# Output projection in two row halves: each 128-row product becomes two 64-row products, of neighbouring chunks, in turns

## The chip, the cores and the metric

The kernel runs on one core of a Trainium2 chip. The metric is the device time of one execution in microseconds (us). TensorE (PE in the rows) multiplies; a product is a weight load (LDWEIGHTS, shown as the engine PEld) and a MATMUL that streams columns through the loaded weights and adds into a PSUM bank. VectorE is DVE, ScalarE is ACT, GpSimd is POOL, SyncE (SP) issues DMAs.

## The reference, cut to what matters

One step of a streaming encoder: two layers over 576 tokens (512 prompt, 64 sample), model width 1024. In each layer a gated feed-forward block (ffn1), an input projection, three kinds of mixers side by side (latent attention, sliding-window attention, a gated recurrence), the output projection, a second feed-forward block (ffn2) and a gated embedding.

```python
def layer_forward(x, p_i, pos, past, w, lb):
    h = x + 0.5 * swiglu(rmsnorm(x, w['ffn1_norm']), w['ffn1_up'], w['ffn1_down'])
    a = rmsnorm(h, w['mix_norm']) @ w['w_in']
    ...
    h = h + jnp.concatenate([o_mla, o_swa, o_hg], axis=-1) @ w['w_out']
    h = h + 0.5 * swiglu(rmsnorm(h, w['ffn2_norm']), w['ffn2_up'], w['ffn2_down'])
    gate = jax.nn.sigmoid(rmsnorm(h, w['ple_norm']) @ w['ple_gate'])
    h = h + gate * (p_i @ w['ple_proj'])
```

The change is in the line with `w_out`: a product of 576 x 1024 by 1024 x 1024.

## The kernel before, in words

All activations are held transposed: 128 features on the partitions, 576 tokens along the free axis, eight such tiles (`KD`) for the 1024 features. A weight array comes in chunks: one chunk holds all that makes 128 output features, eight blocks of 128 x 128. Every chunk is loaded by SP into one of two raw slots (line 465), rounded by ACT into `w_hi` (`split_hi`, line 534), and the rest is put by DVE into `w_lo` (`split_lo`, line 796), both in one of four slots (`W_SLOTS`). ACT and DVE work three chunks ahead (`AHEAD`); before ACT overwrites a slot it waits for `made`, the semaphore that PE raises when a chunk is done.

`dense` (lines 1332 to 1345) multiplies one chunk. For each of eight k tiles it makes three products (weights hi by data hi, hi by lo, lo by hi), each in two halves of 288 tokens, which go to the two banks of the chunk's PSUM slot: 48 MATMULs a chunk, each with 128 rows (the contraction), 128 columns of weights and 288 moving columns. There are four PSUM slots of two banks, used in turns; `ready` waits until the weights are split and the slot was drained.

The output projection (lines 1679 to 1692) does eight chunks `out0` to `out7`, one after the other. Its data are `hid_hi` and `hid_lo`, the mixers' outputs; k goes in the order 3, 4, 5, 6, 7, 0, 1, 2, and in the first chunk `split` waits for the mixers' tiles, the last pair's (k = 2) only before the last k. After every chunk DVE adds the PSUM slot to `h` (line 1212) and raises `drained`; ACT and DVE make `xg_hi` and `xg_lo` of that tile for ffn2 (lines 545, 820), and POOL squares it and adds it up for the norm (lines 1258 to 1263). Then PE starts ffn2, whose first chunk waits for `xg_ready` tile by tile; the norm's sum (`norm`, line 1353) stands after its second chunk.

Row halves are in the kernel before in two places. `by_half` (lines 1471 to 1485) does the recurrence's 64-row products: the products of rows 0 to 63 and those of rows 64 to 127 are issued in turns, for different PSUM banks, in two steps; between these it waits for a semaphore that the last product of the first step raises, because the halves exchange banks. `scores` (lines 1587 to 1599) does 64-row products of both halves for the sliding-window attention. Both are in plain f32, where one product is recorded as two LDWEIGHTS and two MATMULs. `dense` is in fp32r, with one record each. `by_itself` (line 446) is an increment of a semaphore that nobody reads, an instruction of its own that can carry a wait.

Of the kernel before, what the change touches and what calls it, by code (L numbers as in the profile page):

```python
# [30 lines left out]
P = 128  # L31
# [3 lines left out]
HALF = TOK // 2  # L35
KD = D_MODEL // P
# [8 lines left out]
W_SLOTS, RAW_SLOTS, AHEAD = 4, 2, 3  # L45
# [25 lines left out]
def plan():  # L71

    chunks, uses, last_use = {}, {}, []

    def use(name):
        uses[name] = len(uses)

    def chunk(name, *made):
        chunks[name] = len(chunks)
        for m in made or (name,):  # L80
            use(m)
        last_use.append(len(uses) - 1)

    def ffn(f):
        for g, pairs in enumerate(FF_GROUPS):
            for q in range(2 * pairs):
                chunk(f"{f}.{g}.up{q}")
                if g == 0 and q == 1:
                    use(f"{f}.norm")
            for m in range(KD):  # L90
                chunk(f"{f}.{g}.down{m}")

    ffn("ffn1")
    for name in W_IN:
        if name == "spare":
            chunks[name] = len(chunks)
            last_use.append(len(uses) - 1)
            continue
        chunk(name)
        if name == "f1":  # L100
            use("mix.norm")
        if name == "cq1":
            use("ckv.norm")
        if name == "swk":
            use("kr.sum")
            use("cq.norm")
        if name == "g0":
            use("swv.turn")
    for m in range(KD):
        chunk(f"out{m}")  # L110
    ffn("ffn2")
    for half in range(2):
        chunk(f"proj{half}", *(f"proj{half}.{m}" for m in range(4)))
        for m in range(4):
            chunk(f"gate{4 * half + m}")
            if half == 0 and m == 0:
                use("ple.norm")
    assert len(chunks) % W_SLOTS == 0
    return chunks, uses, last_use


CH, US, LAST = plan()
# [74 lines left out]
def hybrid_step(nc, x_t, p_t, w_all, uq, ukv, par_d, logits_d, cos_sin, ident_d, ones_d, head_ones_d, comb_d,  # L197
# [3 lines left out]
    with ctx:  # L201
# [4 lines left out]
        def place(name, shape, dt=F32, at=None):  # L206
            size = int(np.prod(shape[1:])) * (1 if dt == U8 else 4)
            offset = top[0] if at is None else at
            if at is None:
                top[0] += -(-size // 32) * 32  # L210
            return nc.alloc_sbuf_tensor_at(name, shape, dt, offset=offset)
# [8 lines left out]
        hid_hi = place("hid_hi", [P, KD, TOK], F32R)  # L220
        hid_lo_at = top[0]
        hid_lo = place("hid_lo", [P, KD, TOK], F32R)
        w_raw = place("w_raw", [P, RAW_SLOTS, CHUNK_W])
        w_hi = place("w_hi", [P, W_SLOTS, CHUNK_W], F32R)
        w_lo = place("w_lo", [P, W_SLOTS, CHUNK_W], F32R)
# [80 lines left out]
        ps = ctx.enter_context(nc.psum_tensor("ps", [P, 8, 512], F32))  # L306
# [5 lines left out]
        def bank(u):  # L312
            return 2 * (u % (2 if beside_hgrn(u) else 4))

        def beside_hgrn(u):

            return US["ckv"] <= u <= US["swq2"]
# [22 lines left out]
        def ev(name, per, seed=0):  # L340
            return Event(ctx, nc, name, per, seed)
# [4 lines left out]
        made = ev("made", N_US, 8)  # L346
# [63 lines left out]
        att_lo = ev("att_lo", PAIRS)  # L410
        sample_half = ev("sample_half", 3)

        p_split = ev("p_split", 1)
        p_ready = ev("p_ready", 1)
        sig_done = ev("sig_done", 8)
# [30 lines left out]
        def by_itself(engine):  # L446


            engine.sem_inc(passed.sem, 1)
# [869 lines left out]
        def _(pe):  # L1319
# [4 lines left out]
            def ready(layer, n, u, more=0):  # L1324

                pe.wait_ge(wlo_ready.sem, wlo_ready.at(layer, n + 1, more * 4))
                free(layer, u, more)

            def free(layer, u, more=0):

                slots = 2 if beside_hgrn(u) else 4
                pe.wait_ge(drained.sem, drained.at(layer, u + 1 - slots, more * 4))

            def dense(n, u, src_hi, src_lo, kts, w_at=lambda k: k * P, wait=None):

                s = n % W_SLOTS
                for k in kts:
                    if wait is not None:
                        wait(k)
                    wh, wl = (w[:, s, w_at(k):w_at(k) + P] for w in (w_hi, w_lo))  # L1340
                    for i, (w, m) in enumerate(((wh, src_hi), (wh, src_lo), (wl, src_hi))):
                        for c in range(2):
                            ins = pe.matmul(ps[:, bank(u) + c, 0:HALF], w, m[:, k, c * HALF:(c + 1) * HALF],  # L1343
                                            start=(k == kts[0] and i == 0), stop=(k == kts[-1] and i == 2))
                return ins

            def norm(layer, use, acc_count):

                u = US[use]
                free(layer, u)  # L1350
                pe.wait_ge(acc_done.sem, acc_count)
                for c in range(2):
                    ins = pe.matmul(ps[:, bank(u) + c, 0:HALF], ones[:, :], acc[:, c * HALF:(c + 1) * HALF],
                                    start=True, stop=True)
                ins.then_inc(made.sem, 1)
# [3 lines left out]
            def xg_wait(count):  # L1359
                return lambda k: pe.wait_ge(xg_ready.sem, count + k)  # L1360
# [32 lines left out]
            def mixer_inputs(L):  # L1393
                for name in W_IN:
# [9 lines left out]
                    if name == "f1":  # L1404
                        norm(L, "mix.norm", L * 32 + 16)
# [250 lines left out]
            def attention(L):  # L1656
                scores(L, 2)
                turn(L, 0)
                for u in range(UNITS):
                    opens = opens_mla_pair(u + 3) or u == MEAN_SQUARES  # L1660
                    if opens and u + 1 < UNITS:
                        turn(L, u + 1)
                    if u == MEAN_SQUARES:
                        mean_squares(L)
                    if opens_mla_pair(u + 3):
                        project(L, unit(u + 3)[1])
                    if u + 3 < UNITS:
                        scores(L, u + 3)
                    if not opens and u + 1 < UNITS:
                        turn(L, u + 1)  # L1670
                    weigh(L, u)

            pe.wait_ge(const_in.sem, 16 * 9)
            with pe.Fori(0, DEPTH) as L:
                ffn(L, "ffn1")
                mixer_inputs(L)
                attention(L)

                mixed = (3, 4, 5, 6, 7, 0, 1, 2)
                assert US["out0"] % 4 != 2  # L1680

                def split(k):
                    if k == mixed[0]:
                        pe.wait_ge(att_lo.sem, att_lo.at(L, PAIRS - 1))
                        pe.wait_ge(O_lo.sem, O_lo.at(L, 1))
                    if k == mixed[-1]:
                        pe.wait_ge(att_lo.sem, att_lo.at(L, PAIRS))

                for m in range(KD):
                    ready(L, CH[f"out{m}"], US[f"out{m}"])  # L1690
                    dense(CH[f"out{m}"], US[f"out{m}"], hid_hi, hid_lo, mixed,
                          wait=split if m == 0 else None).then_inc(made.sem, 1)
                ffn(L, "ffn2")
                pe.wait_ge(p_ready.sem, p_ready.at(L, 1))
                for half in range(2):
                    n = CH[f"proj{half}"]
                    for m in range(4):
                        u = US[f"proj{half}.{m}"]
                        ready(L, n, u)
                        dense(n, u, p_hi, p_lo, (0, 1), lambda k, m=m: (2 * m + k) * P).then_inc(made.sem, 1)  # L1700
                    for m in range(4 * half, 4 * half + 4):
                        u = US[f"gate{m}"]
                        ready(L, CH[f"gate{m}"], u)
                        last = PAD_US if m == KD - 1 else 0
                        dense(CH[f"gate{m}"], u, xg_hi, xg_lo, KT,
                              wait=xg_wait(L * 32 + 25) if m == 0 else None).then_inc(made.sem, 1 + last)
                        if m == 0:
                            norm(L, "ple.norm", L * 32 + 32)
            pe.wait_ge(acc_done.sem, DEPTH * 32 + 8)
            pe.wait_ge(drained.sem, DEPTH * N_US + 1)  # L1710
            for c in range(2):
                ins = pe.matmul(ps[:, c, 0:HALF], ones[:, :], acc[:, c * HALF:(c + 1) * HALF],
                                start=True, stop=True)
# [159 lines left out]
```

## Time and profile before

| | |
|---|---|
| median of 3 runs | 2558.93 us (2558.86 to 2560.74) |
| profiled execution, its own time | 2559.2 us |
| its span, first to last instruction | 2557.4 us |
| mean granted TensorE clock | 0.985 |
| MATMULs (and LDWEIGHTS) | 19186 each |
| DMA | 196.00 MB, mean 77 GB/s |

Times in the rows are us from the span's start unless marked ns. Matmuls overlap: the time of one (mean ns) is longer than the distance between two. The second layer's output projection runs from 1994.1 to 2045.3 us.

### The profile page before, as it was taken

Reading aid. Unit: us, or ns where it says so; the run is one execution under the profiler, and the core shown is the slowest. Engines: PE = TensorE matmul, PEld = TensorE weight load, DVE = VectorE, ACT = ScalarE, POOL = GpSimd, SP = SyncE. Lnnn points to the kernel's source line nnn. Section 1 sums busy time; section 2 is a strip of 40 time slices with the busy share of each in tenths; the row PEclk is TensorE's granted clock in tenths of the full one; section 3 lists DMA queues with packets and bytes.
Section 4 is the critical chain, followed back from the end, with each engine's and each line's share of the span. In section 5 each row is a group of like instructions: output and inputs, shape, how many; then the busy total and the mean of one; then the engine's idle time right before and its main releaser. Section 6 shows DMA issues by size and latency. Waiting matters only on the chain. (4 is left out here: it accounts for less than half of the span.)

```text
span 2557.4 us, 48070 instructions
## 1 busy us (share of the span) xinstructions
PE 2459.9 (96%) x19186; PEld 2384.1 (93%) x19186; DVE 1233.3 (48%) x1613; ACT 773.0 (30%) x1111; POOL 297.8 (12%) x211
## 2 busy tenths in 40 slices
PE   5999999998899999999999999999989999999996
PEld 5999999987689999999999999999857999999996
DVE  6434334775535434335654343458645354343466
ACT  3212223433543212223232221235245332221232
POOL 3000003101122000004300000040011400000043
PEclk9999999998999999999999999999989999999998
DMA  3322222211012222222223222232110222222222
GB/s 131 113 85 79 86 79 94 85 57 47 1 34 83 82 83 82 83 83 99 83 68 120 74 82 90 74 99 75 51 30 1 67 78 87 77 82 82 82 90 87
DMA packets 58569, 196.00 MB, mean 77 GB/s; under 512 B 8944, under 2 KB 11248, under 8 KB 58296
## 3 DMA queue, kind: packets, MB, share of 16 engines
q1 hardware_dynamic: 56848, 190.70, 22.7%
q10 hardware_dynamic: 1584, 3.37, 0.4%
q8 instruction: 98, 1.61, 0.3%
q14 instruction: 39, 0.32, 0.0%
HBM read 190.16 MB, written 3.88 MB: 76 GB/s over the span
## 5 line engine op out<-in xcount | busy, mean ns | idle before, releaser
L1343 PE MATMUL ps<-xg_hi,w_hi 128*128 128x288 f32 x3616 | 780.4, 297 | 32.4 <-DVE w_lo L796 28.3
L1343 PE MATMUL ps<-xg_lo,w_hi 128*128 128x288 f32 x3616 | 775.5, 296 | 0.0
L1343 PE MATMUL ps<-xg_hi,w_lo 128*128 128x288 f32 x3616 | 775.4, 296 | 0.0
L1343 PEld LDWEIGHTS ps<-xg_hi,w_hi 128*128 128x128 f32 x3616 | 584.2, 189 | 35.3 <-issue 28.3
L1343 PEld LDWEIGHTS ps<-xg_lo,w_hi 128*128 128x128 f32 x3616 | 584.2, 189 | 0.0
L1343 PEld LDWEIGHTS ps<-xg_hi,w_lo 128*128 128x128 f32 x3616 | 584.0, 189 | 0.0
L796 DVE TENSOR_TENSOR w_lo<-w_raw,w_hi 128x1024 fp32r<-128x1024 f32 x347 | 437.3, 1261 | 242.1 <-ACT w_hi L534 237.7
L534 ACT ACTIVATE w_hi<-w_raw 128x1024 fp32r<-128x1024 f32 x347 | 364.0, 1050 | 424.1 <-PE ps L1343 410.9
L1343 PE MATMUL ps<-hid_hi,w_hi 128*128 128x288 f32 x1664 | 356.6, 296 | 0.0
L1343 PE MATMUL ps<-hid_lo,w_hi 128*128 128x288 f32 x1664 | 356.2, 296 | 0.0
L1343 PE MATMUL ps<-hid_hi,w_lo 128*128 128x288 f32 x1664 | 356.2, 296 | 0.0
L1343 PEld LDWEIGHTS ps<-hid_hi,w_hi 128*128 128x128 f32 x1664 | 268.2, 189 | 0.1
L1343 PEld LDWEIGHTS ps<-hid_lo,w_hi 128*128 128x128 f32 x1664 | 268.2, 189 | 0.0
L1343 PEld LDWEIGHTS ps<-hid_hi,w_lo 128*128 128x128 f32 x1664 | 268.2, 189 | 0.0
L890 DVE SCALAR_TENSOR_TENSOR h<-ps,h 128x576 f32 (+1 forms) x96 | 72.7, 758 | 278.7 <-PE ps L1343 278.3
L575 ACT ACTIVATE hid_hi<-val 128x576 f32 (+1 forms) x88 | 60.3, 686 | 479.7 <-DVE val L871 479.7
L1258 POOL TENSOR_TENSOR acc<-h 128x576 f32<-128x576 f32 x9 | 12.0, 1333 | 1619.4 <-DVE h L890 1546.7
L816 DVE TENSOR_TENSOR val<-ps,r 128x576 f32<-128x576 f32 x88 | 66.6, 757 | 217.4 <-PE ps L1343 217.4
L816 DVE TENSOR_TENSOR gate<-ps,r 128x576 f32<-128x576 f32 x104 | 78.7, 757 | 174.0 <-PE ps L1343 172.4
L571 ACT ACTIVATE gate<-gate 128x576 f32<-128x576 f32 x88 | 60.4, 686 | 334.9 <-DVE gate L816 334.9
L1263 POOL TENSOR_TENSOR acc<-acc,sq 128x576 f32<-128x576 f32 x63 | 133.7, 2122 | 4.9
L1261 POOL TENSOR_TENSOR sq<-h 128x576 f32<-128x576 f32 x63 | 104.2, 1654 | 115.1 <-DVE h L1240 46.5
(208 smaller groups left out, 1669.8 us busy)
## 6 DMA issues: line engine op xcount, KB each, us to landing
w_raw<-w_all SPq DMA_DIRECT2D x347, 512.0 KB, 3.4
h<-x_t ACTq DMA_DIRECT2D x1, 2304.0 KB, 9.6
y_t<-y SPq DMA_DIRECT2D x8, 288.0 KB, 2.2
uq_w<-uq SPq DMA_DIRECT2D x2, 768.0 KB, 4.9
p_raw<-p_t SPq DMA_DIRECT2D x2, 576.0 KB, 7.0
ukv_w<-ukv SPq DMA_DIRECT2D x2, 384.0 KB
ckv<-ckv_c SPq DMA_DIRECT2D x2, 256.0 KB, 5.4
ckv_o<-ckv SPq DMA_DIRECT2D x2, 256.0 KB, 2.1
```

Of the source, the lines that this page charges most:

```text
L534: act.activation(w_hi[:, s, :], w_raw[:, n % RAW_SLOTS, :], ACT.Copy).then_inc(whi_ready.sem, 1)
L571: act.activation(gate[:, pr, :], gate[:, pr, :], ACT.Silu).then_inc(silu_done.sem, 1)
L575: act.activation(hid_hi[:, tile + pr + i * 2, :], val[:, pr, :], ACT.Copy) \
L796: dve.tensor_tensor(w_lo[:, s, :], w_raw[:, n % RAW_SLOTS, :], w_hi[:, s, :].bitcast(F32), ALU.subtract).then_inc(wlo_ready.sem, 1)
L816: return dve.tensor_tensor(out, slot(u), halves(r[:, :]), ALU.mult)
L890: dve.scalar_tensor_tensor(halves(h[:, m, :]), slot(v0 + q), 0.5, halves(h[:, m, :]), ALU.mult, ALU.add).then_inc(drained.sem, 1)
L1258: pool.tensor_tensor(acc[:, :], h[:, 0, :], h[:, 0, :], ALU.mult).then_inc(acc_done.sem, 1)
L1261: pool.tensor_tensor(sq[:, :], h[:, t, :], h[:, t, :], ALU.mult).then_inc(sq_done.sem, 1)
L1263: pool.tensor_tensor(acc[:, :], acc[:, :], sq[:, :], ALU.add).then_inc(acc_done.sem, 1)
L1343: ins = pe.matmul(ps[:, bank(u) + c, 0:HALF], w, m[:, k, c * HALF:(c + 1) * HALF], start=(k == kts[0] and i == 0), stop=(k == kts[-1] and ...
```

## The change

The eight chunks become nine stages. In stage s the kernel issues, for every k, i and half c of the tokens, a product of rows 0 to 63 for chunk s (a = 0) and one of rows 64 to 127 for chunk s - 1 (a = 1), each with all 128 weight columns and 288 moving columns. Stage 0 has only the first kind, stage 8 only the second. The upper half of a chunk adds into the banks in which the lower half of that chunk left its sums one stage before; a new semaphore `out_half`, raised by the last lower product of a stage, is waited for at the start of the next. `made` of chunk m is raised at the end of stage m + 1. A `by_itself` stands after the waits of each stage, and after every `split` of stage 0.

```diff
+        out_half = ev("out_half", KD)
...
+            def half_dense(m, a, k, i, c, order):
+
+                s, rows = CH[f"out{m}"] % W_SLOTS, slice(64 * a, 64 * a + 64)
+                w = (w_hi, w_hi, w_lo)[i][rows, s, P * k:P * k + P]
+                x = (hid_hi, hid_lo, hid_hi)[i][rows, k, c * HALF:(c + 1) * HALF]
+                return pe.matmul(ps[:, bank(US[f"out{m}"]) + c, 0:HALF], w, x,
+                                 start=(a == 0 and k == order[0] and i == 0),
+                                 stop=(a == 1 and k == order[-1] and i == 2))
...
-                for m in range(KD):
-                    ready(L, CH[f"out{m}"], US[f"out{m}"])
-                    dense(CH[f"out{m}"], US[f"out{m}"], hid_hi, hid_lo, mixed,
-                          wait=split if m == 0 else None).then_inc(made.sem, 1)
+                for stage in range(KD + 1):
+                    if stage < KD:
+                        ready(L, CH[f"out{stage}"], US[f"out{stage}"])
+                    if stage:
+                        pe.wait_ge(out_half.sem, out_half.at(L, stage))
+                    by_itself(pe)
+                    for k in mixed:
+                        if stage == 0:
+                            split(k)
+                            by_itself(pe)
+                        for i in range(3):
+                            for c in range(2):
+                                for a in range(2):
+                                    if 0 <= stage - a < KD:
+                                        ins = half_dense(stage - a, a, k, i, c, mixed)
+                                        if a == 0 and k == mixed[-1] and i == 2 and c == 1:
+                                            ins.then_inc(out_half.sem, 1)
+                    if stage:
+                        ins.then_inc(made.sem, 1)
```

## Rows read from the trace of the kernel before

**Rows 1.** The page: busy time, share of the span, instructions
```profile
PE 2459.9 (96%) x19186; PEld 2384.1 (93%) x19186; DVE 1233.3 (48%) x1613; ACT 773.0 (30%) x1111; POOL 297.8 (12%) x211
```
**Rows 2.** Chain that ended last, by time: start us, us, what
```profile
1994.14 64.18 PE ps L1343 x480
...
2482.80 51.19 PE ps L1343 x384
```
**Rows 3.** Groups by shape: out<-in, rows*columns, shape xcount | busy us, mean ns | idle before
```profile
L1343 PE MATMUL ps<-hid_hi,w_hi 128*128 128x288 f32 x1664 | 356.6, 296 | 0.0
...
L1603 PE MATMUL ps<-kT,qT 100*128 100x256 f32 x24 | 6.6, 398 | 0.5 <-ACT mv L686 0.5
...
L1353 PE MATMUL ps<-acc,ones 128*128 128x288 f32 x32 | 9.1, 406 | 0.0
...
L1413 PE MATMUL ps<-kr,comb 64*96 64x288 f32 x8 | 2.4, 422 | 2.2 <-DVE c_root L807 2.2
...
L1343 PEld LDWEIGHTS ps<-hid_hi,w_hi 128*128 128x128 f32 x1664 | 268.2, 189 | 0.1
```
**Rows 4.** Busy time by stretch: PE, PEld, DVE, ACT, POOL, granted clock, DMA
```profile
1994.14:2045.33 51.19, 51.19 (x385) 51.19 (x385) 20.21 (x22) 13.68 (x16) 25.52 (x13) 1.00 0.24 79
...
1817.80:1819.20 1.40, 1.28 (x36) 1.18 (x36) 1.40 (x4) 0.00 (x0) 0.00 (x0) 1.00 0.02 6
```
**Rows 5.** Timeline, PE, start of the output projection: start us, us, what
```profile
1994.07 0.53 PE L1343 MATMUL ps<-hid_hi,w_hi 128*128 128x288 f32 x2
...
1995.23 0.42 PE L1343 MATMUL ps<-hid_lo,w_hi 128*128 128x288 f32 x2
```
**Rows 6.** Timeline, two stretches: sliding-window products in row halves, and loads
```profile
602.08 0.39 PE L1599 MATMUL ps<-swk,swq 64*128 64x256 f32 x2
...
602.08 0.60 PE L1599 MATMUL ps<-swk,swq 64*128 64x256 f32 x4
...
601.75 0.52 PEld L1599 LDWEIGHTS ps<-swk,swq 64*128 64x128 f32 x8
```
**Rows 7.** Timeline, PE: lone products of 64 rows, and of 100 rows
```profile
535.96 1.21 PE L1413 MATMUL ps<-kr,comb 64*96 64x288 f32 x4 [1.08 <-DVE c_root L807]
...
665.31 1.10 PE L1603 MATMUL ps<-kT,qT 100*128 100x256 f32 x4 [0.23 <-ACT mv L686]
```
**Rows 8.** Timeline, PE, second step of the recurrence's row halves
```profile
601.06 0.76 PE L1518 MATMUL ps<-eG,kd 64*64 64x64 f32 x18 [0.15 <-PE ps L1518]
```
**Rows 9.** Timeline, PE, from row halves to whole rows
```profile
1809.32 0.53 PE L1518 MATMUL ps<-eG,kd 64*64 64x64 f32 x11
1809.78 0.54 PE L1343 MATMUL ps<-xg_hi,w_hi 128*128 128x288 f32 x2
```
**Rows 10.** Timeline, ACT, end of the output projection
```profile
2046.36 0.78 ACT L545 ACTIVATE xg_hi<-h,par 128x576 fp32r<-128x576 f32 x1 [4.67 <-DVE h L1212]
...
2048.10 1.05 ACT L534 ACTIVATE w_hi<-w_raw 128x1024 fp32r<-128x1024 f32 x1
```
**Rows 11.** Timeline, DVE, the same stretch
```profile
2041.72 1.23 DVE L796 TENSOR_TENSOR w_lo<-w_raw,w_hi 128x1024 fp32r<-128x1024 f32 x1 [1.07 <-ACT w_hi L534]
2045.57 0.76 DVE L1212 TENSOR_TENSOR h<-ps,h 128x576 f32<-128x576 f32 x1 [2.62 <-PE ps L1343]
2046.24 2.43 DVE L820 SCALAR_TENSOR_TENSOR xg_lo<-h,par,xg_hi 128x576 fp32r<-128x576 f32 x2
```
**Rows 12.** Timeline, POOL, and PE's products around them
```profile
2048.13 1.83 POOL L1263 TENSOR_TENSOR acc<-acc,sq 128x576 f32<-128x576 f32 x1
...
2045.37 0.42 PE L1343 MATMUL ps<-xg_hi,w_hi 128*128 128x288 f32 x2
...
2058.16 1.13 PE L1353 MATMUL ps<-acc,ones 128*128 128x288 f32 x4
```
**Rows 13.** Timeline, loads and products of the projection in order
```profile
2004.03 0.43 PE L1343 MATMUL ps<-hid_lo,w_hi 128*128 128x288 f32 x2
2004.16 0.33 PEld L1343 LDWEIGHTS ps<-hid_hi,w_lo 128*128 128x128 f32 x2
```

## The prediction, made before the result was known

> **What bounds the kernel now.** I began with the busy times: TensorE is busy 96% of the span and no other engine more than 48% [rows 1]. Next the chain of waits: it is one unbroken run of TensorE products through the output projection into ffn2 [rows 2], and the group that holds this projection's products has no idle time ahead of it, the one of its loads 0.1 us in all [rows 3]. The table by stretches says the same of the projection alone: 51.19 us, all of it TensorE busy, 384 products of its own (one neighbour is counted with them), clock 1.00, DVE at 20.2, ACT at 13.7, POOL at 25.5 of 51.2 us [rows 4]. So every nanosecond put on TensorE here is a nanosecond of the kernel, and nothing else can give time back.
>
> The distance from product to product is 51.19 / 384 = **133.3 ns** [rows 2]. The stream alone of 288 columns is shorter: the plain f32 products of the norm, two passes at half rate over the same 288 columns, come (1.13 - 0.406) / 3 = 241 ns apart [rows 12, 3], so one pass at full rate is about 120.5 ns. Some 13 ns of each step is not stream. The loads last 189 ns each [rows 3] but lie under the products [rows 13].
>
> **The change, part by part.**
>
> 1. *More products.* 384 whole products a layer become 768 half ones. Stages 1 to 7 hold 48 pairs each, stages 0 and 8 hold 48 halves without a partner. What a half costs and what a pair costs decides everything.
>
> A half has the same 288 moving columns and 128 weight columns; only rows are fewer. Do fewer rows make a product shorter? Four lone f32 records of 64 rows and 288 columns took 1.21 us [rows 7], the four of 128 rows 1.13 [rows 12]. Less the mean length [rows 3] and shared over three steps that is (1.21 - 0.422) / 3 = 0.26 against 0.24 us, and the first of the 64-row ones stands behind a wait with an unhidden load. So half the rows are no cheaper: a lone half costs a whole product's 133.3 ns.
>
> Do two halves run side by side? The sliding-window scores are the nearest rows: 64 rows by 128 columns, both halves in turns, exactly this shape of tile. Two products of 256 columns take 0.39 us together, of which one alone lasts nearly all, and four take 0.60: the second two end 0.21 us after the first two [rows 6]. Whole-height products of 256 columns come (1.10 - 0.398) / 3 = 0.23 us apart [rows 7, 3]. So a pair passes in the time of one. The loads overlap too (eight in 0.52 us where one lasts over 180 ns [rows 6]), and the instruction queue keeps up: the recurrence issues 18 loads and 18 products in 0.76 us with the tail [rows 8], under 45 ns for a load and a product, where a pair here leaves 67.
>
> I therefore take a pair at a whole product's distance, 133.3 ns, plus an estimated 2 ns for the second of the pair (0.21 against 0.23 us leaves little room for more). 14 x 48 = 672 pairs x 2 ns = **+1.3 us**. The bounds: below, 120 ns (a pair that hides all but the stream); above, 267 ns (one after the other), since the rows that show pairs are all in f32 at half rate, and none shows two full-rate streams at once. I stay near the low end because the shape and the pattern of issue are those of the rows.
>
> 2. *One more stage.* Nine stages of 48 steps in place of eight: 2 layers x 48 x 133.3 ns = **+12.8 us**.
>
> 3. *The wait at each stage.* Stages 1 to 8 wait until the last lower product of the stage before has ended. Behind the wait the queue holds all products of the next stage, loads included, so TensorE runs dry. The recurrence has this wait, and the price is visible: 0.15 us from the end of the last product to the start of the next [rows 8]. Added to it is the last product's own length past the usual distance, 296 - 133 = 0.16 us [rows 3], and the first load that nothing hides: the first two products after a wait take 0.53 us, two in mid-stream 0.42, so 0.11 [rows 5]. Together 0.42 us, 8 waits x 2 layers = **+6.7 us**. Bounds: 0.15 x 16 = 2.4 below, 0.6 x 16 = 9.6 above. Who waits for TensorE then is DVE, ACT and POOL, all with slack. The clock stays at 1.00 across two such gaps [rows 4], so it costs nothing more.
>
> 4. *Changing between half and whole rows.* Before, out7 runs into ffn2 without a gap. From a row-half product to a whole one the trace shows: the last half ends at 1809.85, lasts 0.22 and so began at 1809.63; the whole one starts at 1809.78, 0.15 later, where 0.05 would be its stream; and its first pair takes 0.54, not 0.42 [rows 9]. About 0.2 us x 2 = **+0.4 us**. At stage 0 nothing is new: that start comes after a wait already. The `by_itself` increments of stage 0 pass in the queue; at nothing, with at most 0.05 us each, 0.8 in all, above.
>
> 5. *Everything that hangs on `made`.* It is raised one stage later, with the same rhythm, so it shifts with the rest. The weight split is the one with less room: ACT makes chunk m + 3 after the tile of chunk m - 1 is drained, some 0.8 + 0.8 + 1.05 us after the end of stage m now, DVE 1.23 us later [rows 10, 11]. It is needed two stages later, 13 us on; 9 us are left of 16, and no wait arises. PSUM slots: chunk m - 4 was drained three stages ago. At the end, tile 7 reaches `xg_lo` about 3.4 us after out7 (2045.3 to 2048.7) [rows 11], while ffn2's first chunk, begun at 2045.37 [rows 12], comes to k = 7 after 42 x 0.133 = 5.6 us; the squares end at 2050.0 and the norm is at 2058.16 [rows 12]. These distances are the same after the change. SP's raw loads wait for `w_lo`, which has the room just told: nothing.
>
> Sum: 12.8 + 6.7 + 1.3 + 0.4 = **+21.2 us**. The profiled execution took 2559.2 us, 1.8 more than its span and 0.3 above the median of 2558.93, so against the median the forecast is 2558.9 + 21.2 = **2580.1 us**, 0.8% slower.
>
> **Rivals.**
>
> *A. The halves take turns.* If two full-rate streams can't end in PSUM at once, a pair costs two steps. Against it: the f32 pairs. For it: they run at half rate, so two of them together make just one column a cycle, which a single full-rate path would also carry. Price: 672 x 133.3 ns = 89.6 us in place of 1.3, total +109.5, **2668 us**. The Trainium skill speaks on both sides (page "TensorE: Matmul & The Clock Gate"): Part 2, step 4, gives TensorE one write port to PSUM, by which this rival would hold if the port passes one column a cycle; Part 3, "Measured speedup vs the span model", gives 3.07 times for four 32-row tiles of 512 columns, by which the forecast would. No row here tells, since no full-rate products overlap in it. 8%.
>
> *B. Partial overlap.* The 13 ns that are not stream are paid twice, or reads of both halves get into each other's way, and a pair costs 145 to 200 ns. At 160: 672 x 26.7 = 17.9 us, total +37.8, **2597 us**. Against it the 0.21 us a pair [rows 6]. 8%.
>
> *C. Not slower: loads and products fit better in halves.* If the 13 ns over the stream come from loads that wait for the running product on the same rows, then with two row halves one half's load goes in while the other half streams, and every step gets shorter. The point from which this pays: 864 steps x p + 7.1 us = 102.4 us, so p = 110 ns. At 110 ns the time is that of before, **2559 us**. For it: loads of 189 ns are longer than the distance of 133 [rows 3]. Against it: the stream alone is 120 ns; at that floor the sum is 864 x 0.1205 + 7.1 - 102.4 = +8.8 us, 2568. The trace also shows the loads of whole rows begin under a product of the same rows [rows 13]. The Trainium skill (same page, Part 3, "The mechanism") has a rule that would favour the change: a load overlaps with a product in flight only when their row groups differ. Here it doesn't hold as written, since load and product of all 128 rows overlap; if it held, the distance before would be a load plus a stream, not 133 ns. 2% for not slower, 4% for a step near the floor and 2566 to 2573 us.
>
> **How the numbers follow.** The forecast (pairs at 130 to 140 ns, waits 0.3 to 0.55 us, so 2574 to 2588 us) has 78%, rival A 8%, B 8%, C 2% and its weak form 4%. The range of 2569 to 2600 takes in the forecast, half of B and part of the weak form; A and the rest of B stay outside. What a measurement of this kernel can tell from no change is about 0.2%, 5.1 us. Faster by more than that: 1%. Within it: 2%. Slower: 97%, since every case but C is over +8.
>
> **What would show it.** In the profile after, 768 products of 64 rows in each layer; the second layer's projection 51.2 + 10.6 = about 61.8 us long. Step 1: pairs of products that begin within some ns of each other, a pair every 133 to 136 ns; a stage of 6.4 to 6.6 us. Rival A would show stages of 12.8 us for 1 to 7 and 6.4 for 0 and 8. Step 3: eight idle pieces of about 0.15 us on TensorE, each released by its own line, and a first pair that lasts 0.1 us longer. Step 4: a short gap ahead of ffn2's first product. Step 5: no wait of TensorE for `w_lo` or `xg_lo` in or after the projection. I am wrong if stage 1 is not as long as stage 0, if the gaps are over 0.6 us, or if stages 0 and 8, on half the rows, take less than 6.3 us.

## The result, and the profile after

The changed kernel takes **2577.3 us** (median of 4 runs, 2575.8 to 2580.5) against 2558.89 before (4 runs, 2558.76 to 2560.74): ratio 1.0071, 95% interval 1.0058 to 1.0083, so 18.2 us more (14.8 to 21.3). Forecast were 2580.1 us, 21.2 more. The profiled execution took 2578.52 us at a span of 2576.7; its span is 19.3 us longer than the one before, and that is the number the rows below have to give.

The busy times after (compare [rows 1]): 768 products more, the other engines unchanged. In each of the two layers 384 whole products became 768 halves, 384 more a layer.

```profile
PE 2477.2 (96%) x19954; PEld 2397.6 (93%) x19954; DVE 1232.8 (48%) x1613; ACT 772.9 (30%) x1111; POOL 298.1 (12%) x211
```

The chain of waits through the second layer's projection, in order of time (start us, us, what):

```profile
2003.87 6.59 PE ps L1353 x48
...
2010.60 6.65 PE ps L1353 x96
2017.37 6.66 PE ps L1353 x96
...
2051.22 6.65 PE ps L1353 x96
2057.99 6.62 PE ps L1353 x48
2064.61 12.98 PE ps L1344 x96
```

This one view holds most of the answer. A stage of 48 lone halves lasts 6.59 or 6.62 us, a stage of 96 halves in pairs 6.65: the second half of a pair is free. The stages start 6.77 us apart, where 48 steps of 133.3 ns make 6.40: each border costs 0.37 us. The chain is still all TensorE.

The busy time by stretch (PE, PEld, DVE, ACT, POOL, granted clock, DMA), the answer to [rows 4]:

```profile
2003.80:2064.61 60.81, 59.87 (x773) 58.02 (x769) 20.21 (x22) 13.68 (x16) 25.56 (x13) 1.00 0.22 70
```

In the chain above, it is 73.72 us from the projection's first product to the end of ffn2's first 96 (2003.87 to 2077.59); [rows 2] has 64.18 us for the same work: 9.54 us more. Twice that, for two layers, is 19.1 of the 19.3 us. DVE, ACT and POOL do the same in the same time, and the clock stays at 1.00.

How a border and the pairs look, TensorE's timeline:

```profile
2010.03 0.43 PE L1353 MATMUL ps<-hid_hi,w_lo 64*128 64x288 f32 x2
2010.60 0.53 PE L1353 MATMUL ps<-hid_hi,w_hi 64*128 64x288 f32 x4
2010.95 0.45 PE L1353 MATMUL ps<-hid_lo,w_hi 64*128 64x288 f32 x4
2011.21 0.45 PE L1353 MATMUL ps<-hid_hi,w_lo 64*128 64x288 f32 x4
```

Ahead of the wait two lone halves take 0.43 us; after it, four take 0.45, and the next four start 0.26 us later, which is two steps. The last lone product ends at 2010.46, the next begins at 2010.60: 0.14 us of dry engine. The first four take 0.53 us and the next start 0.35 later, not 0.26: 0.09 us more, which I put down to the first load, since no product hides it.

### The profile page after: what moved, and what is told of

The parts are those of the page before. It is cut to its first block and busy times, and to the rows that moved or that the text cites. A ratio compares the mean times of both kernels' runs of the same rounds, so it can differ in the third digit from the quotient of the medians.

```text
span 2576.7 us, 49652 instructions
## 1 busy us (share of the span) xinstructions
PE 2477.2 (96%) x19954; PEld 2397.6 (93%) x19954; DVE 1232.8 (48%) x1613; ACT 772.9 (30%) x1111; POOL 298.1 (12%) x211
## 5 line engine op out<-in xcount | busy, mean ns | idle before, releaser
L1344 PE MATMUL ps<-xg_hi,w_hi 128*128 128x288 f32 x3616 | 780.3, 297 | 32.5 <-DVE w_lo L797 28.4
L1344 PE MATMUL ps<-hid_lo,w_hi 128*128 128x288 f32 x1408 | 301.6, 296 | 0.0
L1344 PE MATMUL ps<-hid_hi,w_lo 128*128 128x288 f32 x1408 | 301.5, 296 | 0.0
L1344 PE MATMUL ps<-hid_hi,w_hi 128*128 128x288 f32 x1408 | 301.4, 296 | 0.0
L1344 PEld LDWEIGHTS ps<-hid_hi,w_hi 128*128 128x128 f32 x1408 | 227.0, 189 | 0.0
L1344 PEld LDWEIGHTS ps<-hid_hi,w_lo 128*128 128x128 f32 x1408 | 227.0, 189 | 0.0
L1344 PEld LDWEIGHTS ps<-hid_lo,w_hi 128*128 128x128 f32 x1408 | 227.0, 189 | 0.0
```

## The experiments

All are edits of the loop over the output projection's chunks alone. The excess is the ratio less one, times the median of the kernel before on the same chip (2556.93 us beside the first four experiments, 2561.17 beside the blocks of 12 and 24, 2558.48 beside the others), with its 95% interval. It is not quite the difference of the medians: for the first run below that is 17.7 us, the excess 14.6. The same kernel varies by more than some of these effects: the 21 runs of the kernel before beside the first four experiments took 2552.60 to 2561.63 us, with a mean granted clock from 0.989 down to 0.984. So small differences are read from the traces, in the stretch around the projection, where the clock is 1.00.

### Waits without a dry engine

```diff
-                for stage in range(KD + 1):
...
+for t in range(8 * KD + 9):
+    if t % 8 == 0 and t < 8 * KD:
+        ready(L, CH[f"out{t // 8}"], US[f"out{t // 8}"])
+        by_itself(pe)
+    if t >= 9 and (t - 9) % 8 == 0:
+        pe.wait_ge(out_half.sem, out_half.at(L, (t - 9) // 8 + 1))
+        by_itself(pe)
...
+                u = t - 9 * a
```

> The upper half lags the lower by nine k steps, not eight, so the last lower product of a chunk ended six steps before its upper half begins and the wait finds it done. My theory (a step of 133.3 ns whether lone or paired, plus 0.37 us for every wait that drains TensorE): 438 steps a layer against 384 of the kernel before, 54 x 0.1333 x 2 = 14.4 us, no gaps, 0.4 us for the change back to whole rows: 2573.7 us, 3.6 below the change. Rival, the stage's price is not the drained queue but the change of banks and chunks: gaps stay and the time is 2577 to 2579 us.

Measured: 2574.62 us, ratio 1.0057 (1.0043 to 1.0071), excess 14.6 us (11.0 to 18.2), where 14.8 was expected. The profiled execution has no border left in its chain, one piece from the first half product to the last:

```profile
1998.11 58.11 PE ps L1353 x768
2056.21 12.69 PE ps L1344 x96
```

58.11 us for 438 steps is 132.7 ns a step. The intervals of this run and of the change overlap in time, so the gain rests on the trace, and it shows more than the 3.6 us expected: to the end of ffn2's first 96 products 70.79 us (1998.11 to 2068.90) against 73.72, which is 2.93 us a layer and 5.9 in both. Eight borders of 0.37 us went and six steps came, 2.2 us a layer. The other 0.8 us have two sources that the timeline shows. The upper half starts about three products ahead of its place (the runs with blocks show more of that). And the last lone halves and ffn2's first 96 whole products come closer together (12.69 us in the second line above, 12.98 in the change). Two starts of ffn2's, 12 products apart, in this run:

```profile
2060.16 0.42 PE L1344 MATMUL ps<-xg_hi,w_hi 128*128 128x288 f32 x2
...
2061.72 0.42 PE L1344 MATMUL ps<-xg_hi,w_hi 128*128 128x288 f32 x2
```

and in the kernel before:

```profile
2050.17 0.42 PE L1343 MATMUL ps<-xg_hi,w_hi 128*128 128x288 f32 x2
...
2051.77 0.42 PE L1343 MATMUL ps<-xg_hi,w_hi 128*128 128x288 f32 x2
```

That is 1.56 us, or 130.0 ns a product, against 1.60 us, or 133.3. The same products can thus come at either distance. What sets it is not shown.

### One more stage of lone halves

```diff
+for run in range(2):
+    for stage in range(5):
+        if stage < 4:
+            ready(L, CH[f"out{4 * run + stage}"], US[f"out{4 * run + stage}"])
...
+                        if 0 <= stage - a < 4:
+                            ins = half_dense(4 * run + stage - a, a, k, i, c, mixed)
```

> Two runs of four chunks each: ten stages a layer, four of them with lone halves in place of two, and the same eight waits. My theory: one more lone stage's worth a layer, 48 x 0.1333 x 2 = 12.8 us above the change, 2590 us. Rival, lone halves cost half a step (half the rows) and the rest of the measured loss is waits: 6.4 us or less above the change, under 2584 us.

Measured: 2590.49 us, ratio 1.0126 (1.0111 to 1.0142), excess 32.2 us (28.4 to 36.3); my theory makes it 31.9. Lone halves cost whole steps; the rival is out. By the trace the excess is 31.0 us: where the last stage of the first run meets the first of the second no wait stands between, and the 96 lone halves take 12.59 us in the chain, 0.2 less than 96 steps of 133.3 ns even with the tail of the last one. The runs with blocks show why.

### No lone halves, the waits kept

```diff
+for m in range(KD):
+    for phase in range(2):
+        if phase:
+            pe.wait_ge(out_half.sem, out_half.at(L, m + 1))
...
+                c, rows = a ^ phase, slice(64 * a, 64 * a + 64)
```

> Both row halves work on the same chunk, one on the first 288 tokens and the other on the last, then they exchange banks after a wait in the middle of the chunk. No lone halves, eight waits a layer. My theory: 384 steps as before, 16 waits x 0.37 = 5.9 us, 0.4 for the change back: 2565.2 us, 6.3 above the kernel before. Rival, pairs themselves cost more than whole products (by 2 ns each or more): over 2567 us.

Measured: 2563.86 us, ratio 1.0027 (1.0018 to 1.0036), excess 6.9 us (4.6 to 9.2), where 6.3 was expected. In the chain a dry piece of 0.14 us stands once a chunk:

```profile
2000.42 6.63 PE ps L1711 x90
2007.06 0.14 issue
2007.19 6.64 PE ps L1711 x93
```

### No lone halves and no dry engine

The same two parts of a chunk (`part(m, phase)` issues one), but the first part of the next chunk is issued before the second part of this one:

```diff
+ready(L, CH["out0"], US["out0"])
+part(0, 0)
+for m in range(KD):
+    if m + 1 < KD:
+        ready(L, CH[f"out{m + 1}"], US[f"out{m + 1}"])
+        part(m + 1, 0)
+    pe.wait_ge(out_half.sem, out_half.at(L, m + 1))
+    part(m, 1)
```

> As the run with exchanged banks, but the first part of the next chunk is issued ahead of the second part of this one, so each wait finds its product done 24 steps ago. No lone halves, no drained queue. My theory: 384 steps of 133.3 ns, 0.4 us for the change back: 2559.3 us, the same as the kernel before within the noise. Rival, a pair costs more than a whole product: 2 ns more would give 2561; rival, it costs less (loads hidden better): at 120.5 ns a step 2549 us.

Measured: 2558.94 us, ratio 1.0002 (0.9993 to 1.0011), excess 0.5 us (-1.8 to 2.8). Everything is in halves, and the time is that of whole rows:

```profile
1996.86 51.07 PE ps L1711 x764
2047.93 12.98 PE ps L1344 x96
```

51.07 us against 51.19 for the same sums before: 384 pairs at 133.0 ns. (The trace has all 768 products; the chain counts 764 of them.) So a pair costs no more than a whole product, and with lone halves and drained queue gone nothing of the loss is left.

### The wait with whole rows

```diff
 for m in range(KD):
     ready(L, CH[f"out{m}"], US[f"out{m}"])
+    if m:
+        pe.wait_ge(made.sem, made.at(L, US[f"out{m - 1}"] + 1))
+        by_itself(pe)
     dense(CH[f"out{m}"], US[f"out{m}"], hid_hi, hid_lo, mixed,
```

> The kernel before, whole rows, with one thing added: every chunk from the second on waits until the last product of the chunk before has ended. 14 waits. My theory (the wait's price is the drained queue, whatever the rows): 14 x 0.37 to 0.41 = 5.2 to 5.7 us above the kernel before. Rival, the price belongs to row halves (two weights to load, change of banks): under 3 us.

Measured: 2563.46 us, ratio 1.0017 (1.0008 to 1.0026), excess 4.3 us (2.0 to 6.7). The time alone would allow the rival's 3 us; the chain of the profiled execution doesn't:

```profile
2009.56 6.63 PE ps L1344 x48
2016.19 0.14 issue
2016.33 6.63 PE ps L1344 x48
```

Chunks start 6.77 us apart, to the hundredth what the stages of the change do, and by the trace the excess is 5.2 us, 14 x 0.37. The price of 0.37 us belongs to the drained queue, not to the halves.

### No two halves side by side

```diff
+for m in range(KD):
+    ready(L, CH[f"out{m}"], US[f"out{m}"])
+    for a in range(2):
+        if a:
+            pe.wait_ge(out_half.sem, out_half.at(L, m + 1))
...
+                    ins = half_dense(m, a, k, i, c, mixed)
```

> All lower products of a chunk, then all upper ones: 768 half products a layer and no two halves side by side, with a wait in the middle of each chunk. My theory (a lone half costs a whole step, 133.3 ns): 384 more steps a layer, 102.4 us, 16 waits x 0.37 = 5.9, 0.4 for the change back: 108.7 us above the kernel before, 2665 to 2668 us. Rival, half the rows take half a step: 6.3 us above, some 2564 us.

Measured: 2663.42 us (2 runs), ratio 1.041 (1.0391 to 1.0429), excess 104.9 us (100.0 to 109.8). Half the rows don't make half a product. The excess is below my 108.7, though within its interval, and the trace shows why. After the first one the waits come 12.73 us apart, where 96 steps and 0.37 us make 13.17; seven such stretches a layer are 6.2 us less, which leaves 102.5 us, and the trace has 102.5. The time is saved where the upper products of one chunk meet the lower ones of the next:

```profile
2059.12 0.43 PE L1353 MATMUL ps<-hid_hi,w_hi 64*128 64x288 f32 x2
2059.40 0.29 PE L1353 MATMUL ps<-hid_lo,w_hi 64*128 64x288 f32 x1
2059.40 0.40 PE L1353 MATMUL ps<-hid_hi,w_hi 64*128 64x288 f32 x1
2059.53 0.29 PE L1353 MATMUL ps<-hid_lo,w_hi 64*128 64x288 f32 x1
2059.64 0.29 PE L1353 MATMUL ps<-hid_hi,w_hi 64*128 64x288 f32 x1
2059.66 0.29 PE L1353 MATMUL ps<-hid_hi,w_lo 64*128 64x288 f32 x1
```

The upper half goes hi-hi, lo-hi, hi-lo in order, two each. At 2059.40 its first lo-hi product starts, and beside it a hi-hi product: the first of the next chunk's lower half, while three of the upper half's are still to start. It has passed them in the queue.

### Halves in blocks of 6, 12 and 24

```diff
                     for k in mixed:
...
-                        for i in range(3):
-                            for c in range(2):
-                                for a in range(2):
+        for a in range(2):
+            if 0 <= stage - a < KD:
+                for i in range(3):
+                    for c in range(2):
```

> The change with its halves in blocks: six lower products of a k, then six upper ones, not in turns. My theory is that products start in the order of issue, and a product waits only for the one before it on its own rows: two halves then overlap only where blocks meet, so twelve products take ten steps: 48 + 7 x 80 + 48 = 656 steps a layer against 384, 72.5 us, and no drained queue, since the last lower product is six steps old when the stage ends: 73 us above the kernel before, 2630 us. Rival, the queue looks ahead and starts the other half's product early: as the change or a little better, 2570 to 2577 us. Rival, no overlap at all: 102.8 us above, 2660 us.

Measured: 2575.06 us (2 runs), ratio 1.0065 (1.0047 to 1.0083), excess 16.6 us (12.0 to 21.2): the rival, and not mine. Twelve products still take six steps. My theory was wrong on the wait as well. Because the two halves run side by side here too, the last lower product of a stage isn't six steps old when the stage ends:

```profile
2013.48 0.30 PE L1353 MATMUL ps<-hid_hi,w_lo 64*128 64x288 f32 x1
2013.59 0.29 PE L1353 MATMUL ps<-hid_lo,w_hi 64*128 64x288 f32 x1
2013.72 0.43 PE L1353 MATMUL ps<-hid_hi,w_lo 64*128 64x288 f32 x2
2013.92 0.50 PE L1353 MATMUL ps<-hid_hi,w_hi 64*128 64x288 f32 x2
```

The last lower product starts at 2013.48, three upper ones follow, and the next stage's first lower product starts 0.44 us after the last lower one, as in the change (2010.16 to 2010.60). TensorE is never dry in the chain, but its lower rows are, and stages still start 6.76 us apart (2007.16 and 2013.92). By the trace the excess is 19.0 us, that of the change. I then set down the look-ahead as a theory and asked how far it goes.

> As the run in blocks, with twelve lower products (two k) and then twelve upper ones. The runs so far suggest a look-ahead: in the run with lone halves the next half's first product starts when four products of the other half are still to come, and no earlier. With four a border, a pair of blocks of n takes 2n - 8 steps (or n, if that is more): 16 steps here, 64 a stage, 96 + 7 x 64 = 544 steps a layer against 384, 42.7 us above the kernel before: 2601 us. Rival, products start in the order of issue (one shared step a border): 22 steps, 704 a layer, 85 us above. Rival, a look-ahead without such a limit: as the change, 17 to 19 us above.

Measured: 2616.97 us, ratio 1.022 (1.019 to 1.0249), excess 56.3 us (48.7 to 63.8).

> The same with 24 and 24. Look-ahead of four: 40 steps a pair of blocks, 80 a stage, 656 a layer, 72.5 us above the kernel before: 2631 us. Rival, order of issue: 46, 740 a layer, 95 us above. Rival, no limit: 17 to 19 us above.

Measured: 2639.6 us, ratio 1.0308 (1.0278 to 1.0338), excess 78.9 us (71.2 to 86.6).

Both lie between "four" and "order of issue", and both give the same number. With s steps a stage, (96 + 7 s - 384) x 2 x 0.1333 us is the excess: s = 71.3 and 83.4. Of 96 products 24.7 steps are saved at 8 borders and 12.6 at 4: 3.1 a border in either. A border in the run with blocks of 12 shows where the fourth went:

```profile
2037.41 0.29 PE L1353 MATMUL ps<-hid_lo,w_hi 64*128 64x288 f32 x1
2037.42 0.39 PE L1353 MATMUL ps<-hid_hi,w_hi 64*128 64x288 f32 x1
2037.54 0.29 PE L1353 MATMUL ps<-hid_lo,w_hi 64*128 64x288 f32 x1
2037.65 0.28 PE L1353 MATMUL ps<-hid_hi,w_hi 64*128 64x288 f32 x1
```

The new half's first product starts at 2037.42 with three of the old half still to start, four steps before its place; its second starts 0.23 us later, not 0.13, which gives back most of a step. With 3.1 a border, blocks of 6 would come to 12 - 6.2 = 5.8 steps, but six products on the same rows take six steps: this fits with what they cost, no more than strict turns.

### What holds a step at 133 ns

```diff
-                        for c in range(2):
-                            ins = pe.matmul(ps[:, bank(u) + c, 0:HALF], w, m[:, k, c * HALF:(c + 1) * HALF],
+            for c, (t0, t1) in enumerate(((0, 384), (384, TOK))):
+                ins = pe.matmul(ps[:, b + c, 0:t1 - t0], w[:, s, P * k:P * k + P], x[:, k, t0:t1],
```

> The kernel before with the tokens of the output projection cut into 384 and 192 columns, not 288 and 288; its result is that of other tokens from 288 on, the work of every engine else the same. It asks what the 13 ns over the stream are. If every product adds 13 ns to its stream: 173 and 93 ns, the same sum, the same time as before. If there is a floor of about 131 ns from the start of one load and product to the next product, which covers the stream of 288 columns: 162 and 131 ns, 192 x 26 ns x 2 = 10 us slower; that would also say why a pair of halves takes just what a whole product takes.

Measured: 2568.26 us, ratio 1.0034 (1.002 to 1.0047), excess 8.7 us (5.1 to 12.0). The timeline of whole-row products, one of 384 and one of 192 columns in each line:

```profile
2010.20 0.45 PE L1707 MATMUL ps<-hid_lo,w_hi 128*128 128x384 f32 x2
2010.49 0.46 PE L1707 MATMUL ps<-hid_hi,w_lo 128*128 128x384 f32 x2
2010.78 0.45 PE L1707 MATMUL ps<-hid_hi,w_hi 128*128 128x384 f32 x2
```

A couple takes 0.29 us in this layer, where two products of 288 columns take 0.267: the same columns, the same number of loads, 24 ns more. In the first layer the same loop takes 54.69 us, 0.285 a couple, against 55.76 in the second; with equal parts it is 51.30 in either, so both together are 7.9 us more. A fixed 13 ns on each product can't give that. But the floor of 131 ns as I had put it, from each start to the next, isn't there either:

```profile
2009.82 0.25 PE L1707 MATMUL ps<-hid_hi,w_lo 128*128 128x192 f32 x1
2009.91 0.46 PE L1707 MATMUL ps<-hid_hi,w_hi 128*128 128x384 f32 x2
```

The product after one of 192 columns starts 0.09 us later, and the 192 columns start 0.20 after the 384. I had expected 0.131 and 0.162: the sum came out near, the parts did not. Nor is 133.3 ns fixed for 288 columns, as the run with the lag showed. So what the step holds beyond its stream stays open, and the 120.5 ns of stream itself is an estimate from f32 products that no run tested.

## Why the prediction was right

All excesses side by side, in us: what I expected, what the times gave, and twice the second layer's difference in the chain, from the projection's first product to the end of ffn2's first 96 (64.18 us before).

| run | runs | expected | by the times | by the trace |
|---|---|---|---|---|
| the change | 4 | 21.2 | 18.2 (14.8 to 21.3) | 19.1 |
| waits without a dry engine | 5 | 14.8 | 14.6 (11.0 to 18.2) | 13.2 |
| one more stage of lone halves | 4 | 31.9 | 32.2 (28.4 to 36.3) | 31.0 |
| no lone halves, waits kept | 11 | 6.3 | 6.9 (4.6 to 9.2) | 6.3 |
| no lone halves, no dry engine | 11 | 0.4 | 0.5 (-1.8 to 2.8) | -0.3 |
| the wait with whole rows | 11 | 5.2 to 5.7 | 4.3 (2.0 to 6.7) | 5.2 |
| no halves side by side | 2 | 108.7 | 104.9 (100.0 to 109.8) | 102.5 |
| blocks of 6 | 2 | 73 | 16.6 (12.0 to 21.2) | 19.0 |
| blocks of 12 | 2 | 42.7 | 56.3 (48.7 to 63.8) | 55.4 |
| blocks of 24 | 2 | 72.5 | 78.9 (71.2 to 86.6) | 78.9 |
| 384 and 192 columns | 5 | 0 or 10 | 8.7 (5.1 to 12.0) | 7.9 (both layers) |

**Step 1, pairs.** The main choice, that two halves pass in one step, was right, and my addition of 2 ns was not needed: 1.3 us forecast, none measured (the run with everything in halves, 0.5 us in all, its trace 0.12 us a layer below whole rows). The rows of the kernel before had shown pairs only in f32 at half rate; fp32r at full rate does the same. Rival A (turns, 2668 us) and B are out. Of the two readings of the Trainium skill (page "TensorE: Matmul & The Clock Gate") the traces agree with the table of Part 3, "Measured speedup vs the span model", where tiles of different rows run together: here two 64-row products at full rate, into different banks, pass in one step of 133.0 ns, and the single write port of Part 2, step 4, didn't slow them.

**Step 2, the ninth stage.** 12.8 us forecast. In the chain, 48 lone halves last 6.59 and 6.62 us with their tails, a stage of pairs 6.65, and doubling the lone stages moved the excess from 18.2 to 32.2 us (by the traces from 19.1 to 31.0).

**Step 3, the waits.** 6.7 us forecast, 16 x 0.37 = 5.9 measured. The mechanism was right and the size a little off: 0.42 a wait was put together from rows, of which the dry piece was 0.15 in the recurrence and is 0.11 to 0.14 here, and the unhidden load was 0.11 and is 0.09. The run that adds the wait to whole rows, where nothing else changes, shows the same 0.37. Both errors of size, 1.3 us on the pairs and 0.8 on the waits, went the same way, so the sum came out 2.1 us above the trace's.

**Step 4, back to whole rows.** 0.2 us a layer forecast. TensorE's timeline, the projection's last two halves and ffn2's first four products:

```profile
2064.19 0.42 PE L1353 MATMUL ps<-hid_hi,w_lo 64*128 64x288 f32 x2
2064.54 0.53 PE L1344 MATMUL ps<-xg_hi,w_hi 128*128 128x288 f32 x2
2064.91 0.42 PE L1344 MATMUL ps<-xg_lo,w_hi 128*128 128x288 f32 x2
```

The last half started one step after 2064.19, so at 2064.32; 0.22 later the whole one starts, 0.09 above a step, and its couple takes 0.37 to the next where two steps are 0.27. That is 0.19.

**Step 5, what hangs on `made`.** No new wait. TensorE's longest waits for `w_lo` and `xg_lo` are those of the start and of layer two's first norm, as before:

```profile
PE ps L1344 <- DVE w_lo L797: 28.4, 1, 28.4
...
PE ps L1344 <- DVE xg_lo L821: 3.9, 1, 3.9
```

At the end of the projection DVE's last add starts at 2064.65, 0.04 us after the products' end, and the rest follows at the distances of [rows 11]:

```profile
2064.65 0.76 DVE L1213 TENSOR_TENSOR h<-ps,h 128x576 f32<-128x576 f32 x1 [2.96 <-PE ps L1353]
2065.32 2.43 DVE L821 SCALAR_TENSOR_TENSOR xg_lo<-h,par,xg_hi 128x576 fp32r<-128x576 f32 x2
```

The sum by the trace is 2 x (6.40 + 8 x 0.37 + 0.19) = 19.1 us, against 21.2 forecast and 18.2 (14.8 to 21.3) measured. **Rival C** had no ground: with the loads doubled and spread over two halves the step stayed at 133.0 ns, so whatever is not stream doesn't go when one half's load runs beside the other half's stream. No version beat the kernel before; the best in halves equals it.

## What to carry to other kernels

Splitting a product over row halves gives TensorE nothing when all 128 rows were in use: a half costs what the whole does unless another half runs beside it, and then the pair costs what one whole product does. So count the halves without a partner and the points at which the queue runs dry. Here 96 lone steps cost 12.8 us and 16 drained queues 5.9; a wait for a product that ended some steps ago costs nothing (six steps in the run with the lag, 24 in the last one with exchanged banks), but it is the order on the engine that counts and not the order of issue, as the blocks of six showed, and two halves that exchange banks of the same chunk need no lone stage. In a timeline, the distance between starts is the price, not the length of a product.

## What the runs showed of the hardware that I had not expected

Products of one row half pass those of the other in the queue: with the halves in blocks of six the time was that of strict turns, and in the run with no two halves side by side the next half's first product started ahead of three of the other's. The look-ahead is short, worth about three steps at each border, by two block sizes alike. The Trainium skill (the same page, Part 3, "The mechanism") has products start in program order; these timelines show otherwise across row halves, and the measurement decides.

The step of an fp32r product is not stream plus a constant: 384 and 192 columns together took 285 ns in the first layer and 290 in the second (the chain below has the second, 192 couples and the last one's tail) where twice 288 takes 267. And the same whole products of 288 columns came 133.3 ns apart in one kernel and 130.0 in another.

```profile
1995.11 55.86 PE ps L1707 x384
```
